# A decoder layer on eight cores: the head and the sums reordered, and five of sixteen last products moved to GpSimd

## The edit

In the head, `eprod` and slices of the third and fourth chunk alternate on TensorE, the column sums `ssum` come behind the fourteenth step instead of ahead of the thirteenth, VectorE takes the last `wscale` calls ahead of `wt(1)` to `wt(3)`, `eh(6)` and `eh(7)` come one at a time, and two small activations on ScalarE name the next function ahead of its use. `sum4` comes two groups later (the fourth one product later), and `pair` ahead of the mixing products. In the tail, ScalarE multiplies five tiles by `g_fin` and writes the norm factor of half 1 into PSUM bank 4 for VectorE, then into `rfin` for GpSimd; VectorE makes 11 products of half 1 and GpSimd 5; the stores follow both.

```diff
+        BYPOOL = (0, 2, 4, 6, 8)
+        BYDVE = [n for n in range(16) if n not in BYPOOL]
...
+            for n in range(16):
+                e.wait_ge(s_fy, n + 1)
+                store(n, 0)
+            for i, n in enumerate(BYDVE):
+                e.wait_ge(s_fy, 17 + i)
+                store(n, 1)
+                if i % 2 == 1:
+                    e.wait_ge(s_fp, i // 2 + 1)
+                    store(BYPOOL[i // 2], 1)
...
+            e.wait_ge(s_rq2, 4)
+            for n in BYPOOL:
+                xt = x1T[:, n, 512:1024]
+                e.tensor_tensor(out=xt, in0=xt, in1=rfin[:, 512:1024], op=ALU.mult).then_inc(s_fp, 1)
...
-                        if j == 3:
-                            ssum(0)
-                            ssum(1)
                         if j == 1:
-                            for m in range(2, 6):
-                                eprod(m)
+                            eprod(2)
+                            slices(range(2), (3,))
+                            eprod(3)
+                            slices(range(2, 4), (3,))
+                            eprod(4)
+                            eprod(5)
                             e.wait_ge(s_ex, 3)
-                            slices(range(4), (2, 3))
+                            slices(range(4), (2,))
...
                             elif kk == 14:
+                                ssum(0)
+                                ssum(1)
...
-                if j in (11, 19, 27):
-                    sum4((j - 11) // 8)
+                if j in (13, 21, 29):
+                    sum4((j - 13) // 8)
...
+                    if u == 0 and x == 4:
+                        sum4(3)
                     if split and x == 3:
-                        if u == 0:
-                            sum4(3)
...
             squares01(0)
+            e.activation(out=warm[:], in_=eps_c[:], func=AF.Exp)
...
             squares01(3)
+            e.activation(out=warm[:], in_=eps_c[:], func=AF.Ln)
...
+                if t == 1:
+                    e.activation(out=bank[4], in_=rfin[:, ts], func=AF.Exp, scale=-0.5).then_inc(s_rq2, 1)
                 e.activation(out=rfin[:, ts], in_=rfin[:, ts], func=AF.Exp, scale=-0.5).then_inc(s_rq2, 1)
...
+                    if 2 * k in BYPOOL:
+                        e.activation(out=x1T[:, 2 * k, 512:1024], in_=x1T[:, 2 * k, 512:1024], func=AF.Copy, scale=g_fin[:, 2 * k:2 * k + 1])
...
             wt(0)
-            wt(1)
             wscale(2)
             for i in range(3):
                 eh(i)
-            wt(2)
-            wt(3)
             wscale(3)
+            wt(1)
             wscale(4)
-            for i in range(4, 9):
+            for i in range(2, 7):
                 wt(i)
             tree(2)
-            wt(9)
-            wt(10)
+            for i in range(7, 11):
+                wt(i)
...
-                if n == 6:
-                    for i in range(6, 8):
-                        eh(i)
+                if n == 7:
                     e8()
...
+                if n in (5, 6):
+                    eh(n + 1)
...
+                if ng >= 3 and (ng - 1) % 4 >= 2:
+                    pair(ng - 1)
                 if h == 1:
                     for cg in range(2):
+                        if ng == 15 and cg == 1:
+                            pair(15)
...
-                if ng >= 3 and (ng - 1) % 4 >= 2:
-                    pair(ng - 1)
-            pair(15)
...
-                e.scalar_tensor_tensor(out=x1T[:, n, ts], in0=x1T[:, n, ts], scalar=g_fin[:, n:n + 1], in1=rfin[:, ts], op0=ALU.mult, op1=ALU.mult).then_inc(s_fy, 1)
+                e.scalar_tensor_tensor(out=x1T[:, n, ts], in0=x1T[:, n, ts], scalar=g_fin[:, n:n + 1], in1=bank[4] if t else rfin[:, ts], op0=ALU.mult, op1=ALU.mult).then_inc(s_fy, 1)
...
-            for n in range(16):
+            for n in BYDVE:
                 final(n, 1)
```

More of the change, by code:

```diff
@@ L326, in build @@
         s_w6, s_wc, s_wq, s_ra = S("last_w6"), S("w_sums"), S("w_in_place"), S("relu")
-        s_fy = S("final_y")
+        s_fy, s_fp = S("final_y"), S("final_y_pool")
         s_out = S("out")
@@ L425, in sp, with store @@
             e.dma_start(out=e2, in_=e2_d[:, :]).then_inc(s_e2, 16)
-            for i in range(32):
-                t, n = divmod(i, 16)
-                e.wait_ge(s_fy, i + 1)
+            def store(n, t):
                 e.dma_start(out=out_d[n * 128:(n + 1) * 128, 512 * t:512 * t + 512], in_=x1T[:, n, 512 * t:512 * t + 512]).then_inc(s_out, 16)
+            for n in range(16):
[7 more added lines that the diff above has]
+                    store(BYPOOL[i // 2], 1)
             e.wait_ge(s_out, 512)
```

## What the kernel has to compute

```
h = rmsnorm(x, g1);  z = h @ w_in                 # 2048 -> 3 x 1024
a = S5(z[:, :1024])                               # 64 groups, 64 complex states, then GLU
b = SGU(z[:, 1024:])                              # gelu, layernorm, causal 128x128 mixing
x = x + concat(rmsnorm(a), rmsnorm(b)) @ w_out
x = x + relu(rmsnorm(x) @ w_up)^2 @ w_down        # 2048 -> 8192 -> 2048
y = rmsnorm(x) * norm_final_g
```

## Where the time went without the edit

| | |
|---|---|
| time, median of 3 | 1642.38 us (1642.26 to 1642.61) |
| the profiled execution's own time, and its span | 1640.56 us, 1639.0 us |
| TensorE, VectorE, ScalarE, GpSimd busy | 96%, 75%, 37%, 19% |
| chain that ended last | PE 87%, DVE 7%, issue 2%, DMA 2%, ACT 1% |
| last two pieces of `w_hist` | issued near 9 us, landed 43.4 us after (median) |
| load of ScalarE's table ahead of the first exponentials (L1153) | 32.76 to 34.04 us |
| VectorE's last 16 products | from 1623.22 us, 10.69 us |

### Its profile

One profiled execution on the slowest core, in us unless ns is written; L12 is line 12 of the kernel. 1 busy time (PEld: TensorE's weight loads), 2 busy tenths in 40 slices (PEclk: granted clock), 3 DMA queues, 4 the chain that ended last, 5 costly groups with the idle time before them and its releaser, 6 DMA issues.

```text
span 1639.0 us, 27101 instructions; the slowest of 8 cores (1636.2 to 1639.0 us)
## 1 busy us (share of the span) xinstructions
PE 1565.7 (96%) x8210; PEld 759.9 (46%) x8372; DVE 1227.9 (75%) x3559; ACT 605.2 (37%) x816; POOL 312.9 (19%) x484
## 2 busy tenths in 40 slices
PE   3999999999999999999999999999999999999995
PEld 1444454545456556544444444444444444444442
DVE  7877888888767467564689887677777777677887
ACT  4674645555351324462644400242003410144122
POOL 2000036767000045137000000000000000000100
PEclk9999999999999999999999999999999999999998
DMA  9953445555762836794635556655566556565856
GB/s 168 166 100 62 78 76 125 106 114 107 142 106 36 166 82 139 125 224 66 96 52 86 83 89 90 90 83 88 89 90 87 83 89 91 85 89 85 131 76 205
DMA packets 46476, 169.85 MB, mean 104 GB/s; under 512 B 5856, under 2 KB 7264, under 8 KB 41472
## 3 DMA queue, kind: packets, MB, share of 16 engines
q0 software_dynamic: 30160, 125.93, 51.2%
q1 hardware_dynamic: 16176, 42.18, 8.6%
HBM read 274.35 MB, written 17.56 MB: 178 GB/s over the span
## 4 chain that ended last, share of the span: by engine, by line
PE 87%; DVE 7%; issue 2%; DMA 2%; ACT 1%; POOL 0%; DVEq 0%; ACTq 0%; POOLq 0%
PE PA L1078 23%; PE PB L1078 21%; PE PA L761 20%; PE PA L805 5%; PE PA L964 5%; PE PA L767 3%; DVE arena L1462 2%; DMA arena<-w_hist 2%; PE PA L938 2%; PE PB L661 2%; PE PA L1118 1%; PE PA L1110 1%; PE PB L964 1%; PE PB L888 1%; DVE arena L2120 1%
## 5 line engine op out<-in xcount | busy, mean ns | idle before, releaser
L1078 PE MATMUL PA<-arena 128*128 128x512 bf16 x1756 | 391.9, 379 | 3.7 <-DVE arena L2039 1.2
L761 PE MATMUL PA<-arena 128*128 128x512 bf16 x1637 | 375.7, 380 | 2.5 <-ACT arena L1196 0.3
L1078 PE MATMUL PB<-arena 128*128 128x512 bf16 x1631 | 363.3, 379 | 2.5 <-DVE arena L2009 0.7
L1078 PEld LDWEIGHTS PA<-arena 128*128 128x128 bf16 x1792 | 175.2, 98 | 214.0 <-issue 4.3
L1078 PEld LDWEIGHTS PB<-arena 128*128 128x128 bf16 x1664 | 162.7, 98 | 197.3 <-issue 1.2
L1645 DVE SCALAR_TENSOR_TENSOR arena<-PB,arena 128x128 bf16<-128x128 f32 x896 | 196.0, 284 | 74.2 <-PE PB L661 73.9
L761 PEld LDWEIGHTS PA<-arena 128*128 128x128 bf16 x1680 | 160.2, 98 | 178.2 <-issue 2.9
L2039 DVE TENSOR_TENSOR arena<-arena,PA 128x512 f32<-128x512 f32 x184 | 119.2, 682 | 34.0 <-PE PA L1078 28.8
L1386 ACT ACTIVATE arena<-PA 128x512 f32<-128x512 f32 x16 | 9.3, 583 | 290.9 <-PE PA L1078 290.9
L805 PE MATMUL PA<-arena 128*128 128x512 bf16 x491 | 113.0, 379 | 1.1
L2039 DVE TENSOR_TENSOR arena<-arena,PB 128x512 f32<-128x512 f32 x136 | 88.6, 683 | 33.1 <-PE PB L1078 33.0
(11 more groups left out here) (268 smaller groups left out, 1912.4 us busy)
## 6 DMA issues: line engine op xcount, KB each, us to landing
arena<-slabs POOLq DMA_DIRECT2D x146, 512.0 KB, 6.1
arena<-xp POOLq DMA_DIRECT2D x30, 1024.0 KB, 10.8
arena<-w_uv POOLq DMA_DIRECT2D x4, 2048.0 KB, 17.6
arena<-xT SPq DMA_DIRECT2D x16, 512.0 KB, 7.8
yT<-arena SPq DMA_DIRECT2D x32, 256.0 KB, 3.0
tab<-arena SPq DMA_DIRECT2D x8, 768.0 KB, 11.1
arena<-tab SPq DMA_DIRECT2D x8, 768.0 KB, 5.8
arena<-w_hist POOLq DMA_DIRECT2D x3, 1024.0 KB, 27.9
```

The lines of the kernel that those rows point to most:

```text
L761: i = e.matmul(bank[2 * (k % 2) + h], lhsT=xr[n % 4][:, 256 * kk + 128 * cc:256 * kk + 128 * cc + 128], rhs=Wssm[:, kk, 512 * h:512 * h + ...
L1078: o = e.matmul(bank_of(u, m), lhsT=w_[:, i, :], rhs=X[:, i, :], start=(first and i == 0), stop=(i == 7), skip_group_check=not first)
```

## Measured

Run time stayed within half a per cent, down by 0.45%.

The kernel after takes 1635.15 us (median of 6 runs) against 1642.42 us of the kernel before, measured beside it; the ratio is 0.9955, with a 95% interval from 0.9942 to 0.9967. That is 7.3 us less.

A forecast was written before the change was run, and what follows sets the result against it. TensorE is busy for 96% of the span, so a microsecond counts only where TensorE waits or behind its last product. The terms 2 + 4 + 0.8 = 6.8 us gave 1635.6 us, range 1632.4 to 1639.2.

The forecast's parts named there:

- Head: First products: weights scaled earlier could put TensorE 4 us ahead near 66 us; 2 us gained, between 0 and 4.
- Middle: Waits of 1.3, 2.7 and 0.6 us at the column sums nearly all go and TensorE keeps it: 4 us.
- Tail: After the last sum: fewer VectorE products save 3.3 us, but stores set the end; 0.8 us gained, 0 to 1.5.
- The way to a slower kernel: VectorE's late angles stall TensorE at 92 us, Middle gives 3 us, GpSimd slows VectorE 3 us: 1645.5 us; slower: chance 0.02.

The follow-up runs named there:

- e8: Not a run: a code table VectorE makes, before in one block with eh(6) and eh(7) at the start of step 6, after in step 7.

## Afterwards

### Why the prediction was right in its sum, and wrong in what made it

The prediction said 1635.6 us, from 2 us gained in the head, 4 in the middle and 0.8 in the tail; measured were 1635.15 us. The number holds, its reasons only in part: three terms came out smaller than forecast, and the largest gain of all was in none of them. That what was missing and what was too much came to nearly the same is luck.

- **The main cause was missed.** In the kernel before, VectorE made three tables (`eh(6)`, `eh(7)`, `e8`) in one block of 4.15 us, from 134.28 to 138.43 us, in the middle of the block sums of the history (the products over the rows before the core's own). TensorE waited 3.13 us for the reads behind that block, at 140 us, on all 8 cores; on the slowest core the block of products behind the wait then took 5.30 in place of 3.62 us at a granted clock of 0.52. The change makes one table in each step instead. From the first block sum to the sums of the own rows the history takes 362.6 us after and 367.5 before: 4.9 us, nearly all of it 3.1 of waiting and 1.7 at half clock. With that edit alone the kernel took 1636.91 us against 1640.55 (ratio 0.9966, 0.9942 to 0.9991); with the whole change except that edit it took 1640.58 against 1641.35 (0.9996, 0.9986 to 1.0006). The wait stood in the list of TensorE's waits, 3.1 us in one piece, nearly as much as four waits in front of the sums together (3.3). The step that failed was to take the head, the sums and the tail for the whole change: the prediction put the moved tables at nothing, without a reason, and they gave the most.

- **Head: 2 us forecast, no gain shown.** The forecast was that TensorE would be 4 us early behind the first products and would keep 2 of them. The early lead came, 5.5 us at 60 us. So did the reason why it isn't kept: the next step needs VectorE's angles, and VectorE had gained only 2 us (from its scaling of the second weights to its first angle of the next set it took 44.3 us, from 35.63 to 79.94, and 46.35 before, from 34.55 to 80.90). The wait came at 80 us, not at 92, and was 2.2 to 2.8 us. Behind it the clock fell on 6 of 8 cores, and 32 products took 8.75 us in place of 7.07 on the slowest. That cost next to nothing here: on the two cores where the clock stayed at full, TensorE waited 2.1 us for the next two angles, where the others waited 0.6, and all 8 took 56.1 to 56.7 us from the first product of the history to the first block sum (51.7 to 52.0 before). At the first block sum the lead was 1.0 us after and 0.6 with the head alone, but three kernels with the old head came to it 0.7 to 1.2 us ahead of the kernel before, too. On a second chip two kernels with the new head were 0.8 us behind. With the head alone the kernel took 1641.18 us against 1640.55 (ratio 0.9992, 0.9963 to 1.0021), which is no difference.

- **Middle: 4 us forecast, 2.9 measured.** That the waits in front of the sums of squares (`sum4`) would go was right: from the first product with `w_out` to the first MLP product it took 116.1 us in place of 120.6, 4.5 less. That TensorE would keep it was not: the fourth sum, one product later, holds up VectorE's first steps in the MLP, and TensorE waits 2.25 us for them where it had waited 0.6 for the sum. The MLP, to its last eight units, took 753.5 us in place of 751.9; on two cores, the slowest among them, the clock fell behind this wait as well, and it took 755.2 and 755.6. With the sums' part of the change alone the kernel took 1638.66 us against 1640.55 (ratio 0.9977, 0.9944 to 1.001), so the 2.9 us stand on the traces.

- **Tail: 0.8 us forecast, none measured.** The argument, that the stores and not the products set the end, was right and the size near. Moving five products to GpSimd cut VectorE's products from 10.69 to 7.33 us, and the time from the last sum to the end stayed at 18 us (18.1 before, 18.3 after, 18.1 with the tail alone), since the DMA engines that store the tiles set it: with the last 16 stores cut to half their columns and all products kept it was 14.1 us. With the tail's part alone the kernel took 1640.70 us against 1640.55 (ratio 0.9985, 0.9957 to 1.0013). The prediction had the stores as the limit already before; there the end came only 4.7 us behind VectorE's last product, near the 4.1 us of the run with halved stores, so the products were nearly as late as the stores, and it is with the change that the stores alone set the end (8.3 us behind). In the window of the last products the stores moved 263 GB/s before at a busy share of 0.81, so 325 GB/s while busy. The Trainium skill, HBM Reference, Specifications (TRN2), gives about 358 GB/s for each core when both cores of a pair stream; these rows lie near it, below.

- **The way to a slower kernel**, which the prediction put at 1645.5 us (its pieces, 3 us lost, 3 gained, 3 lost, add up to 1645.4), had two pieces that came true in part (a stall behind VectorE's angles, less from the middle) and one that did not: VectorE was not slowed by GpSimd. Its 11 products beside GpSimd's five took 0.67 us each (7.33 / 11), as its 16 did alone (10.69 / 16). The Trainium skill, SBUF — State Buffer, "SBUF: two separate sides", says that a VectorE instruction with two inputs in SBUF and a GpSimd instruction that reads SBUF lock each other out of a shared port pair. The factor in PSUM leaves VectorE one such input, so by that rule it should not be held up, and the trace agrees (0.67 us). No run here had the factor in SBUF for both engines, so that the bank was needed is not shown.

By stretches, on the medians of the cores: 1.0 (up to the first block sum, not shown to be the head's) + 4.9 (tables) + 2.9 (sums) - 1.7 (half clock near 480 us, see below) - 0.2 (tail) = 6.9 us, against 7.3 us timed. Of the forecast's 6.8 us, 2 + 4 + 0.8, these places gave at most 1.0 + 2.9 - 0.2 = 3.7.

What stays open is the size of each part in the time of the kernel: tables, sums, head and tail alone measured 3.6, 1.9, -0.6 and -0.2 us, together 4.7, and their intervals reach 4 to 5 us to each side, more than the difference to 7.3.

### What to carry to other kernels

Put every line of a diff beside the list of waits of the engine that bounds the kernel, and let no wait of that list go unexplained, above all one that comes once and is long: here a helper's work done in one lump, though its engine was busy for only 6.0 of the 8 us before it. An early lead is worth only what the next engine in the chain also gains, and a sum that is moved later must be followed on the side of those who read it, too. Work taken off the engine in front of a store is worth nothing where the stores' bytes set the end.

### What the runs showed of the hardware

- A wait of TensorE can cost half as much again as it lasts: behind the wait of 3.13 us at 140 us the products ran at a granted clock of 0.52 and a block took 5.30 in place of 3.62 us. In the five kernels here that have this wait the clock fell behind it on 36 of 40 cores. Behind a wait of 2.18 us near 81 us, 32 products took 8.75 in place of 7.07 us; but there the next wait was for VectorE, and was shorter by about as much (0.6 in place of 2.1 us), so the lost clock cost next to nothing.

- Whether the clock falls behind a short wait differs from core to core and from one execution to the next. Near 480 us TensorE waits 1.34 us for the same addition in every kernel here. In the execution before, it stayed at full clock behind that wait on all 8 cores; after, it fell on 5 of 8 (1 to 5 of 8 in the other six kernels). Core 5 of after:

```profile
479.62 0.62 PE L660 MATMUL PB<-t_ones_bf,arena 128*128 128x1 bf16 x8 [1.34 <-DVE arena L1654]
...
480.53 5.31 PE L785 MATMUL PA<-arena 128*128 128x512 bf16 x16
```

  and core 2 of before:

```profile
485.47 0.63 PE L645 MATMUL PB<-t_ones_bf,arena 128*128 128x1 bf16 x8 [1.34 <-DVE arena L1630]
...
486.61 3.40 PE L767 MATMUL PA<-arena 128*128 128x512 bf16 x15
```

  That is 1.7 us on a core with no change in the program there. Since the slowest core sets the time, part of the spread between runs may come from it; this was not tried.

- GpSimd's multiplication of 128x512 f32 took 1.23 us (6.16 / 5) beside VectorE's, against 0.67 us of VectorE.
